# Down projection of a two-layer streaming encoder: the last 8 of 22 inner tiles by seven products on pairs of outputs

## The chip, the cores and the metric

The program runs on one core of a Trainium2 chip. The core has a matrix engine (TensorE, PE in the profile, with its weight loads shown apart as PEld), a vector engine (VectorE, DVE), a scalar engine (ScalarE, ACT), a general engine (GpSimd, POOL) and a queue engine that issues most transfers (SyncE, SP). The metric is the device time of one launch in microseconds, the median of several runs.

## The reference, cut to what matters

The reference is one step of a two-layer encoder trunk for 512 prompt tokens and 32 sample tokens, so 544 tokens in all. Each layer ends with a gated feed-forward block and a layer norm:

```python
D_MODEL = 1024
D_FF = 2816
gate, up = jnp.split(x @ lw['w_up'], 2, axis=-1)
x = layer_norm(ALPHA * x + (jax.nn.silu(gate) * up) @ lw['w_down'], lw['ln2_g'], lw['ln2_b'])
```

The change touches the product with `w_down`: 2816 inner rows (22 tiles of 128) by 1024 outputs (8 tiles of 128), for 544 tokens, once in each of the two layers.

## The kernel before

Features lie on the partitions and the 544 tokens along the free axis, in two halves of 272. Every fp32 operand of a large product is split into a high and a low part (`hh`, `hl` for the hidden rows, `whi`, `wlo` for weights), and a product is three matmuls: high by high weight, low by high weight, high by low weight. ACT writes each high part with a copy that rounds, and DVE subtracts it from the source for the low part.

Weights go through the kernel in units. SP loads a unit into one of four slots (`raw`), ACT writes `whi` (`next_hi`), DVE writes `wlo` (`next_lo`), both into one of two buffers, PE uses them (`wide`, line 887) and counts `w_used`. PE waits for the unit's `w_lo`, ACT waits for `w_used` of the unit two before. Each engine works through its own instructions strictly in the order in which they are written out, so where a step stands in the text of an engine decides when it can begin.

The up projection before it computes 17 pairs of gate and up columns by a seven-product scheme (`pair_products`, line 1320): inner halves and token halves make a 2 by 2 by 2 block product, and seven block products of 12 matmuls each replace eight. `weight_sum` and `weight_lo` on DVE and `weight_hi` and `keep` on ACT feed it, with eight weight slots. The front of the layer has the same scheme with four slots (`front_product`, line 1290).

In the last of the 17 pairs, ACT and DVE already split the hidden rows (`h_hi`, `h_lo`, in the lists named `tail`). The last gated rows come out of `pair_h` on DVE, after the last of the seven products; behind it DVE splits the last eight hidden tiles.

The down projection then takes 24 units per layer: eight outputs, each in three units of 8, 8 and 6 inner tiles (`DOWN`). After an output DVE adds the result to the scaled residual (`residual`, of which `early_center` and `add_to_sum` prepare the layer norm), ACT squares it and multiplies it by the norm's gain, and POOL adds the squares up. After the first unit of output 1 PE makes an early estimate of the mean (`early_mean`, line 1262). In the last layer PE also turns gained rows ahead of time (`rows_ahead`) and the closing norm ends the program.

Of the kernel before, what the change touches and what calls it, by code (L numbers as in the profile page):

```python
# [25 lines left out]
F32R = mybir.dt.float32r  # L26
# [48 lines left out]
DOWN = [(0, 8), (8, 8), (16, 6)]  # L75
# [200 lines left out]
def program(nc, A, OUT, ctx):  # L276
# [54 lines left out]
    xs = at_off("xs", 65280, [P, OF_PAIR, 2, 4 * HALF])  # L331
    yr = at_off("yr", 0, [P, KD, T], F32R)
# [61 lines left out]
    for s in range(RAW):  # L394
# [10 lines left out]
        "xb_sum": 8, "xb_hi": 4 + OF_PAIR, "xb_lo": 4 + OF_PAIR, "wt_sum": 3 * (FRONT + PAIRS), "wt_hi": OF_PAIR * (FRONT + PAIRS),  # L405
        "wt_lo": OF_PAIR * (FRONT + PAIRS), "pr_done": OF_PAIR * (FRONT + PAIRS), "pr_kept": 4 * (FRONT + PAIRS), "pr_lin": 3 * (FRONT + PAIRS),
# [13 lines left out]
        "up_lin": 2 * STD_F, "up_sig": STD_F, "up_gate": STD_F, "up_h": STD_F, "h_hi": KF, "h_lo": KF,  # L420
# [151 lines left out]
    def block_source(i):  # L572

        name = PRODUCTS[i][:3]
        return x_quarter(int(name[1]) - 1, int(name[2]) - 1) if name[0] == "x" else block_sum(i)

# [166 lines left out]
    def _(sp):  # L743
# [17 lines left out]
        for l in layers():  # L761
# [48 lines left out]
            def pair_read(l, n):  # L810

                p = (n - RAW - U_PAIRS) // 2
                if 0 <= p < PAIRS:
                    sp.wait_ge(*at("wt_lo", l, OF_PAIR * (p + 1)))
                    passed(sp, "sp")
                return not 0 <= p < PAIRS
# [4 lines left out]
            for c in range(8):  # L821
                for j, (k0, kn) in enumerate(DOWN):
                    n = U_DN + 3 * c + j
                    load(l, n, raw3(n, kn, P), w_dn[l, c, :, k0:k0 + kn, :], first=pair_read(l, n))
# [17 lines left out]
    def _(pe):  # L842
# [414 lines left out]
        def early_mean(layer, which, name):  # L1257

            pe.wait_ge(*tile_freed(name, layer))
# [217 lines left out]
        for l in layers():  # L1477
# [185 lines left out]
            for c in range(8):  # L1663
                for j, (k0, kn) in enumerate(DOWN):
                    n = U_DN + 3 * c + j
# [6 lines left out]
                    wide(dst, n, kn, hh, hl, k0=k0, start=j == 0, stop=j == 2,  # L1672
                         ready=(lambda a: at("h_lo", l, (k0 + a) // 2 * 2 + 2)) if c == 0 else None).then_inc(*inc("w_used"))
                    if c == 1 and j == 0:
                        early_mean(l, 1, "dn0")
                    if l == LAST and c == 7 and j < 2:
                        rows_ahead(l, j)
            if l == LAST:
                last_norm(l)
            else:  # L1680
                norm_groups(l, 1)
                assert ngroup[0] == GROUPS, ngroup
                assert ntile[0] == TILES, (ntile, TILES)
# [3 lines left out]
    def _(act):  # L1687
# [40 lines left out]
        def next_hi(l, n):  # L1728
# [17 lines left out]
            elif U_DN <= n < UNITS:  # L1746
                hi_part(l, n, width=DOWN[(n - U_DN) % 3][1] * P)
            else:
                hi_part(l, n)
# [138 lines left out]
        def last_norm(l):  # L1888
            last_square(l, "dn7")
            act.wait_ge(*end_at("vector", "var"))  # L1890
            for dst, name in ((small[:, 70:75], "std"), (token_stats[:, :, 1], "std_hi"), (token_stats[:, :, 65], "std_hi2")):
# [67 lines left out]
        for l in layers():  # L1959
# [439 lines left out]
            for q in range(2, AHEAD):  # L2399
                weight_hi(l, q)  # L2400
            tail = {1: [(h_hi, 0), (h_hi, 2)], 2: [(h_hi, 4), (next_hi, U_DN)], 3: [(h_hi, 6)], 4: [(h_hi, 8), (h_hi, 10), (next_hi, U_DN + 1)],
                    5: [(h_hi, 12)], 6: [(h_hi, 14), (h_hi, 16), (h_hi, 18), (h_hi, 20)]}
            def split_h(i):

                for step, n in tail[i]:
# [31 lines left out]
            for n in range(U_DN, UNITS):  # L2437
                c, j = divmod(n - U_DN, 3)
                if U_DN < n < UNITS - 1 or n == UNITS - 1 and l < LAST:
                    next_hi(l, n + 1)  # L2440
                if l == LAST and (c, j) == (1, 1):
                    act.wait_ge(S_("gain_load"), 192)
                    copy(gain_split[0:SPREAD, 0:512], gain_rows[0])
                    copy(gain_split[0:SPREAD, 512:1024], gain_rows[1]).then_inc(*end_inc("scalar", "gain_hi"))
                if j == 0 and c == 1:
                    early_mean(l, 1)
                    if l < LAST:
                        gain_columns(1)
                if j == 2:
                    for k in ((0, 1) if c == 0 else (c + 1,) if c < 7 else ()):  # L2450
                        residual_of(l, k)
                    for k in ((0, 1) if c == 2 else (c - 1,) if c > 2 else ()):
                        square(l, 1, k)
                        if l == LAST:
                            gained(l, k)
                        else:
                            gained_hi(1, k)
# [7 lines left out]
    def _(dve):  # L2465
# [13 lines left out]
        def next_lo(l, n):  # L2479
# [26 lines left out]
            elif U_DN <= n < UNITS:  # L2506
                lo_part(l, n, width=DOWN[(n - U_DN) % 3][1] * P)
# [17 lines left out]
        def scaled_hi(l, k):  # L2525

            dve.wait_ge(*at("res_a", l, k + 1))
            dve.scalar_tensor_tensor(y[:, k, :], f32(xh[:, k, :]), ALPHA, y[:, k, :], ALU.mult, ALU.add).then_inc(*inc("res_b"))

# [97 lines left out]
        def last_norm(l):  # L2627
# [6 lines left out]
            tt(mean_sq, mean, mean, ALU.mult).then_inc(*end_inc("vector", "mean_sq"))  # L2634
            dve.tensor_scalar(token_stats[:, :, 0], mean, -1.0, None, ALU.mult).then_inc(*end_inc("vector", "mean_hi"))
# [105 lines left out]
        for l in layers():  # L2741
# [664 lines left out]
            for j in range(2 * STD_F - 1):  # L3406
# [10 lines left out]
                for step, i in x_steps.get(j, ()):  # L3417
# [9 lines left out]
                    5: [(h_lo, 12), (next_lo, U_DN + 1)], 6: [(h_lo, 14), (h_lo, 16), (h_lo, 18), (h_lo, 20)]}  # L3427
# [34 lines left out]
            for i in range(1, OF_PAIR):  # L3462
# [4 lines left out]
                for step, n in tail[i]:  # L3467
                    step(l, n)
            for c in range(8):
                for j in range(3):  # L3470
                    if (c, j) not in ((0, 0), (7, 2)) or (c, j) == (7, 2) and l < LAST:
                        next_lo(l, U_DN + 3 * c + j + 1)
                    if l == LAST and (c, j) == (1, 1):
                        dve.wait_ge(*end_at("scalar", "gain_hi"))
                        tt(gain_split[64:66, 0:512], gain_rows[0][64:66], f32(gain_split[64:66, 0:512]), ALU.subtract)
                        tt(gain_split[64:66, 512:1024], gain_rows[1][64:66], f32(gain_split[64:66, 512:1024]), ALU.subtract).then_inc(*end_inc("vector", "gain_lo"))
                    if (c, j) == (1, 2):
                        early_center(l, 1, 0)
                        if l < LAST:
                            gain_columns(l, 1)  # L3480
                    if l < LAST and j == 1:
                        for k in {3: (0, 1), 4: (2,), 5: (3,), 6: (4,), 7: (5,)}.get(c, ()):
                            gained_lo(l, 1, k)
                    if l < LAST and (c, j) == (7, 2):
                        gained_lo(l, 1, 6)
                    if (c, j) == (6, 2):
                        early_center(l, 1, 7)
                residual(l, 1, c, f"dn{c}", used_unit(l, U_DN + 3 * c + 2))
# [7 lines left out]
    def _(pool):  # L3496
# [17 lines left out]
        for l in layers():  # L3514
# [50 lines left out]
            if l == LAST:  # L3565
                pool.wait_ge(*at("h_lo", l, KF))
# [3 lines left out]
                pool.memset(f32(token_stats), 0.0).then_inc(S_("gain_zero"), 1)  # L3570
                pool.wait_ge(S_("gain_zero"), 3)
# [41 lines left out]
```

## Time and profile before

| what | value |
|---|---|
| median of 3 runs | 1970.7 us (1969.81 to 1974.7) |
| profiled execution, span | 1971.2 us |
| busy PE, PEld | 1941.0 us (98%), 1855.7 us (94%) |
| busy DVE, ACT, POOL | 1355.2 us (69%), 889.4 us (45%), 85.4 us (4%) |
| down projection, layer 0 and layer 1 | from 849.08 us, from 1817.81 us; the second ends at 1955.69 us |

The profiled execution's own time is its span, 1971.2 us from the first to the last instruction; nothing lies around it in the record. It is 0.5 us above the median of the runs. A matmul's recorded duration includes its way through the array, so in a dense stream the distance from start to start is what it costs, not the duration.

### The profile page before, as it was taken

How to read it: one execution, taken by the hardware profiler on the slowest of the kernel's cores; microseconds unless marked ns; L12 is line 12 of the kernel's file. 1: busy time of each engine (PE TensorE's matmuls, PEld its weight loads, DVE VectorE, ACT ScalarE, POOL GpSimd, SP SyncE). 2: the span in 40 equal slices, each digit the busy share in tenths (PEclk: the TensorE clock that was granted, in tenths of full speed). 3: DMA queues.
4: the chain of work that ended last, by engine and by line, in shares of the span. 5: the costliest groups of instructions: out<-in, count | busy, mean ns of one | idle time of the engine just before them, and what ended most of it. 6: DMA issues, size and time to landing. Idle time of an engine off the chain costs nothing. (4 is left out here: it accounts for less than half of the span.)

```text
span 1971.2 us, 42968 instructions
## 1 busy us (share of the span) xinstructions
PE 1941.0 (98%) x17826; PEld 1855.7 (94%) x17826; DVE 1355.2 (69%) x2241; ACT 889.4 (45%) x1596; POOL 85.4 (4%) x100
## 2 busy tenths in 40 slices
PE   7999999999999999999999999999999999999998
PEld 6899998988999999999988999988989999999998
DVE  5688737773379998863468876477625899889432
ACT  5464145443344455553356522354433454556322
POOL 2000001000010000000010000010000200000100
PEclk9999999999999999999999999999999999999999
DMA  5233313121232233333323332232213222333321
GB/s 171 75 99 82 82 43 107 53 67 44 65 98 86 78 99 103 108 89 89 92 76 93 80 91 66 61 90 57 72 31 97 86 86 76 107 108 94 90 89 54
DMA packets 288272, 164.29 MB, mean 83 GB/s; under 512 B 9096, under 2 KB 279920, under 8 KB 288080
## 3 DMA queue, kind: packets, MB, share of 16 engines
q1 hardware_dynamic: 284048, 152.07, 27.8%
q0 software_dynamic: 3552, 8.36, 1.4%
q8 instruction: 142, 2.33, 0.5%
q10 hardware_dynamic: 480, 1.13, 0.2%
q14 instruction: 50, 0.41, 0.1%
HBM read 156.86 MB, written 4.66 MB: 82 GB/s over the span
## 5 line engine op out<-in xcount | busy, mean ns | idle before, releaser
L2467 DVE TENSOR_TENSOR wlo<-raw,whi 128x1024 fp32r<-128x1024 f32 (+2 forms) x372 | 325.7, 883 | 286.1 <-ACT whi L1689 284.8
L1689 ACT ACTIVATE whi<-raw 128x512 fp32r<-128x512 f32 (+1 forms) x371 | 287.7, 783 | 431.9 <-PE acc L887 361.9
L887 PE MATMUL acc<-xh,whi 128*128 128x272 f32 x992 | 228.0, 311 | 3.5 <-DVE xl L2467 3.1
L887 PE MATMUL acc<-xl,whi 128*128 128x272 f32 x992 | 204.9, 288 | 0.0
L887 PE MATMUL acc<-xh,wlo 128*128 128x272 f32 x992 | 204.7, 288 | 0.0
L887 PEld LDWEIGHTS acc<-xh,whi 128*128 128x128 f32 x992 | 156.0, 188 | 19.4 <-issue 14.0
L887 PEld LDWEIGHTS acc<-xh,wlo 128*128 128x128 f32 x992 | 155.9, 189 | 0.0
L887 PEld LDWEIGHTS acc<-xl,whi 128*128 128x128 f32 x992 | 155.8, 188 | 0.0
L1320 PE MATMUL ring<-xb,whi 128*128 128x272 f32 x768 | 146.4, 288 | 2.2 <-ACT xf L1689 2.1
L887 PE MATMUL acc<-hh,whi 128*128 128x272 f32 x704 | 146.8, 290 | 0.0
L887 PE MATMUL acc<-hl,whi 128*128 128x272 f32 x704 | 145.2, 287 | 0.0
L887 PE MATMUL acc<-hh,wlo 128*128 128x272 f32 x704 | 145.1, 287 | 0.0
L1320 PEld LDWEIGHTS ring<-xb,whi 128*128 128x128 f32 x768 | 120.5, 188 | 3.1 <-DVE wlo L2467 2.5
L887 PEld LDWEIGHTS acc<-hl,whi 128*128 128x128 f32 x704 | 111.0, 188 | 0.0
L1320 PE MATMUL ring<-xb,wlo 128*128 128x272 f32 x384 | 110.7, 288 | 0.0
L887 PEld LDWEIGHTS acc<-hh,whi 128*128 128x128 f32 x704 | 110.0, 188 | 0.5 <-DVE wlo L2467 0.3
L887 PEld LDWEIGHTS acc<-hh,wlo 128*128 128x128 f32 x704 | 109.9, 188 | 0.0
L1689 ACT ACTIVATE xf<-ring 128x272 f32<-128x272 f32 x120 | 47.6, 397 | 95.8 <-PE ring L1320 91.9
L3512 POOL TENSOR_TENSOR sq<-sq 128x544 f32<-128x544 f32 x24 | 41.5, 1729 | 980.6 <-ACT sq L1769 980.6
L873 PE MATMUL acc<-xh,whi 128*128 128x272 f32 (+1 forms) x384 | 81.1, 293 | 0.0
L873 PE MATMUL acc<-xh,wlo 128*128 128x272 f32 (+1 forms) x384 | 79.8, 289 | 0.0
L873 PE MATMUL acc<-xl,whi 128*128 128x272 f32 (+1 forms) x384 | 79.5, 288 | 0.0
(514 smaller groups left out, 4573.1 us busy)
## 6 DMA issues: line engine op xcount, KB each, us to landing
raw<-in_w_in_dram SPq DMA_DIRECT2D x104, 512.0 KB, 4.0
raw<-in_w_up_dram SPq DMA_DIRECT2D x88, 512.0 KB, 4.0
raw<-in_w_down_dram SPq DMA_DIRECT2D x32, 512.0 KB, 4.1
raw<-in_w_o_dram SPq DMA_DIRECT2D x16, 512.0 KB, 4.1
raw<-in_w_down_dram SPq DMA_DIRECT2D x16, 384.0 KB, 3.5
raw<-in_w_pc_dram SPq DMA_DIRECT2D x16, 256.0 KB, 2.8
raw<-in_w_pb_dram SPq DMA_DIRECT2D x16, 256.0 KB, 2.7
raw<-in_w_pa_dram SPq DMA_DIRECT2D x16, 256.0 KB, 2.7
```

Source lines behind the costliest of these rows:

```text
L873: last = pe.matmul(dst[:, at_:at_ + x1 - x0], wq[:, k * P:(k + 1) * P], x[:, k, x0:x1], start=k == 0 and q == 0, stop=k == KD - 1 and q == 2)
L887: last = pe.matmul(dst[:, b * 512:b * 512 + HALF], w[:, c:c + P], x[:, k0 + a, b * HALF:(b + 1) * HALF], start=start and a == 0 and q == 0 ...
L1320: last = pe.matmul(dst[:, 0:HALF], w[:, k * P:(k + 1) * P], block_of(i, part)[:, k, :], start=first and k == 0 and r == 0, stop=k == 3 and ...
L1689: return act.activation(dst, src, ACT.Copy)
L2467: return dve.tensor_tensor(out, a, b, op)
L3512: pool.tensor_tensor(sq[:, 0, :], sq[:, 1 + (k - 1) % 2, :], sq[:, 0, :], ALU.add).then_inc(*inc("sq_sum"))
```

## The change

The first 14 inner tiles stay as they were, in two units of 8 and 6 tiles for each output (`DIRECT`). The last 8 inner tiles of two neighbouring outputs are computed together by seven block products: four pairs of outputs, each pair with two weight units of 8 tiles. The order of the twelve events is written out in `DOWN_ORDER`: three direct outputs, then pairs and direct outputs in turn, then two direct outputs.

The hidden rows of the last 8 tiles are no longer split tile by tile. In their place DVE makes four block sums from them (128 by 1088 elements each) and ACT and DVE split seven blocks, during direct outputs 0, 1 and 2. Per pair, DVE makes three weight sums and seven low parts, ACT seven high parts and four copies out of PSUM (`down_keep`), and DVE five additions into the residual (`down_add`). The weight slots are the four halves of the two buffers. The norm's preparation moves: the early mean from output 1 to output 3, the centring and the sums behind it, and the gains of the first rows to the last two outputs, since the blocks lie where the next layer's input is written. The diff, cut to its core:

```diff
-DOWN = [(0, 8), (8, 8), (16, 6)]
+DIRECT = [(0, 8), (8, 6)]
+K_DIRECT = 14
+DOWN_ORDER = [("direct", 0), ("direct", 1), ("direct", 2), ("pair", 0), ("direct", 3), ("pair", 1),
+              ("direct", 4), ("pair", 2), ("direct", 5), ("pair", 3), ("direct", 6), ("direct", 7)]
...
 # SP
+                p = down_pair_of(n - RAW)
+                if p is not None:
+                    sp.wait_ge(*at("wt_lo", l, OF_PAIR * (PAIRS + p + 1)))
...
 # PE
+        def down_products(layer, p):
+            for i, b in enumerate((DOWN_A, DOWN_C, DOWN_A, DOWN_B, DOWN_A, DOWN_B, DOWN_A)):
+                pe.wait_ge(*at("wt_lo", layer, OF_PAIR * (PAIRS + p) + i + 1))
+                if p == 0:
+                    pe.wait_ge(*at("xb_lo", layer, OF_PAIR + H_ORDER.index(i) + 1))
+                if i in (0, 1, 3):
+                    bank_unused(layer, b)
+                    if p > 0:
+                        pe.wait_ge(*down_added(layer, p - 1, 5 if i == 0 else 3))
+                else:
+                    pe.wait_ge(*at("pr_kept", layer, 4 * (PAIRS + p) + {2: 1, 4: 2, 5: 3, 6: 4}[i]))
+                w1, w2 = down_weights(i)
+                first = i in (0, 1, 3)
+                for k in range(4):
+                    for r, (w, part) in enumerate(((w1, 0), (w1, 1), (w2, 0))):
+                        last = pe.matmul(bank[b][:, 0:HALF], w[:, k * P:(k + 1) * P], h_part(i, part)[:, k, :],
+                                         start=first and k == 0 and r == 0, stop=k == 3 and r == 2, skip_group_check=True)
+                last.then_inc(*inc("pr_done"))
...
-                    if c == 1 and j == 0:
+                    if c == 3 and j == 0:
                         early_mean(l, 1, "dn0")
...
 # ACT
-                    5: [(h_hi, 12)], 6: [(h_hi, 14), (h_hi, 16), (h_hi, 18), (h_hi, 20)]}
+                    5: [(h_hi, 12)]}
...
+            for e, (kind, c) in enumerate(DOWN_ORDER):
+                n = U_DN + 2 * e
+                if kind == "pair":
+                    down_weight_hi(c, 2)
+                    down_weight_hi(c, 3)
+                    down_keep(c, 0)
+                    down_weight_hi(c, 4)
+                    down_keep(c, 1)
+                    down_weight_hi(c, 5)
+                    down_keep(c, 2)
+                    down_weight_hi(c, 6)
+                    act.sem_inc(*inc_by("w_hi", 2))
+                    down_keep(c, 3)
+                    unit_done(c, 4)
+                    next_hi(l, n + 2)
+                    if c == 1:
+                        square(l, 1, 0)
+                        square(l, 1, 1)
+                    elif c == 2:
+                        square(l, 1, 2)
+                        square(l, 1, 3)
+                    elif c == 3:
+                        square(l, 1, 4)
+                    unit_done(c, 6)
+                    continue
                 if e > 0:
                     next_hi(l, n + 1)
+                if c == 0:
+                    residual_of(l, 0)
+                    residual_of(l, 1)
+                    h_block_hi(0)
+                    h_block_hi(1)
...
+                if e + 1 < len(DOWN_ORDER) and DOWN_ORDER[e + 1][0] == "pair":
+                    down_weight_hi(DOWN_ORDER[e + 1][1], 0)
+                    down_weight_hi(DOWN_ORDER[e + 1][1], 1)
+                elif n + 2 < UNITS or not last:
+                    next_hi(l, n + 2)
...
 # DVE
-                    5: [(h_lo, 12), (next_lo, U_DN + 1)], 6: [(h_lo, 14), (h_lo, 16), (h_lo, 18), (h_lo, 20)]}
+                    5: [(h_lo, 12), (next_lo, U_DN + 1)]}
...
+            def h_block_sum(i):
+                if i == H_S3:
+                    a, b, op = h_quarter(0, 0), h_quarter(1, 0), ALU.subtract
+                elif i == H_S2:
+                    a, b, op = h_quarter(1, 1), h_quarter(1, 0), ALU.subtract
+                    dve.wait_ge(*at("pr_done", l, OF_PAIR * PAIRS))
+                elif i == H_S1:
+                    a, b, op = h_source(2), h_quarter(0, 0), ALU.add
+                else:
+                    a, b, op = h_quarter(0, 1), h_source(2), ALU.subtract
+                if i > 0:
+                    dve.wait_ge(*at("xb_sum", l, 4 + min(i, 2)))
+                dve.wait_ge(*at("pr_h", l, 2 * PAIRS))
+                tt((h_quarter(1, 0), h_source(2), h_source(4), h_source(6))[i], a, b, op).then_inc(*inc("xb_sum"))
...
+            for e, (kind, c) in enumerate(DOWN_ORDER):
+                n = U_DN + 2 * e
+                if kind == "pair":
+                    down_weight_lo(c, 2)
+                    down_weight_lo(c, 3)
+                    down_weight_lo(c, 4)
+                    down_weight_lo(c, 5)
+                    down_add(c, 1)
+                    down_weight_lo(c, 6)
+                    dve.sem_inc(*inc_by("w_lo", 2))
+                    down_add(c, 2)
+                    next_lo(l, n + 2)
+                    down_add(c, 3)
+                    down_add(c, 4)
+                    down_add(c, 5)
+                    continue
+                if e > 0:
+                    next_lo(l, n + 1)
+                if c == 0:
+                    for i in (H_S3, H_S2, H_S1, H_S4):
+                        h_block_sum(i)
+                    h_block_lo(0)
+                    h_block_lo(1)
+                elif c == 1:
+                    h_block_lo(2)
+                    h_block_lo(3)
+                elif c == 2:
+                    h_block_lo(4)
+                    h_block_lo(5)
+                elif c == 3:
+                    for k in (0, 1):
+                        centered_sum(l, 1, k)
...
+                if e + 1 < len(DOWN_ORDER) and DOWN_ORDER[e + 1][0] == "pair":
+                    p = DOWN_ORDER[e + 1][1]
+                    down_weight_lo(p, 0)
+                    down_weight_sum(p, 0)
+                    down_weight_lo(p, 1)
+                    down_weight_sum(p, 1)
+                    down_weight_sum(p, 2)
+                elif n + 2 < UNITS or not last:
+                    next_lo(l, n + 2)
+                if c == 1:
+                    h_block_lo(6)
...
+                if c < 5:
+                    residual_tile(l, c)
+                else:
+                    if c < 7:
+                        dve.wait_ge(*down_added(l, c // 2, 5 if c % 2 else 3))
+                    residual(l, 1, c, f"dn{c}", used_unit(l, n + 1))
```

## Rows read from the trace of the kernel before

**Rows 1.** Head of the page: span, busy time of each engine, granted clock in 40 slices.

```profile
span 1971.2 us, 42968 instructions
PE 1941.0 (98%) x17826; PEld 1855.7 (94%) x17826; DVE 1355.2 (69%) x2241; ACT 889.4 (45%) x1596; POOL 85.4 (4%) x100
```

**Rows 2.** Chain that ended last, around the second down projection: start, length, what.

```profile
1805.91 12.07 PE ring L1320 x96
1840.80 0.92 PE ring L1262 x4
...
1841.72 99.46 PE acc L887 x792
```

**Rows 3.** Waits of PE in the whole program: us in total, times, longest.

```profile
PE acc L1290 <- DVE wlo L2467: 1.8, 2, 1.0
...
PE acc L887 <- DVE wlo L2467: 0.2, 1, 0.2
```

**Rows 4.** Busy time of each engine during the second down projection.

```profile
1817.81:1955.69 137.88, 137.88 (x1099) 137.41 (x1097) 53.39 (x58) 44.98 (x58) 15.66 (x21) 1.00 0.24 70
```

**Rows 5.** Timeline around the start of the second down projection: start, duration, what.

```profile
1817.81 0.42 PE L887 MATMUL acc<-hh,whi 128*128 128x272 f32 x2
...
1823.82 0.43 DVE L2467 TENSOR_TENSOR hid<-gs,hid 128x272 f32<-128x272 f32 x1
1824.17 4.89 DVE L2467 TENSOR_TENSOR hl<-hid,hh 128x1088 fp32r<-128x1088 f32 x4
1828.98 0.95 DVE L2467 TENSOR_TENSOR wlo<-raw,whi 128x768 fp32r<-128x768 f32 x1
...
1829.98 0.52 PE L887 MATMUL acc<-hh,whi 128*128 128x272 f32 x2
```

**Rows 6.** Timeline at the start of the first down projection.

```profile
849.08 0.42 PE L887 MATMUL acc<-hh,whi 128*128 128x272 f32 x2
...
855.09 0.44 DVE L2467 TENSOR_TENSOR hid<-gs,hid 128x272 f32<-128x272 f32 x1
```

**Rows 7.** Groups by shape, 1560 to 1700 us: busy us, mean ns, idle before.

```profile
L2467 DVE TENSOR_TENSOR xs<-y 128x1088 f32<-128x1088 f32 x2 | 2.6, 1286 | 0.0
L2467 DVE TENSOR_TENSOR wlo<-raw,whi 128x1024 fp32r<-128x1024 f32 x11 | 13.4, 1218 | 0.2 <-ACT whi L1689 0.2
L2467 DVE TENSOR_TENSOR wlo<-raw,whi 128x512 fp32r<-128x512 f32 x9 | 5.9, 683 | 0.0
L2467 DVE TENSOR_TENSOR y<-y,acc 128x544 f32<-128x544 f32 x3 | 2.1, 709 | 0.0
L2467 DVE TENSOR_TENSOR gs<-xf,ring 128x272 f32<-128x272 f32 x6 | 2.6, 431 | 0.1
...
L1689 ACT ACTIVATE whi<-raw 128x1024 fp32r<-128x1024 f32 x11 | 11.7, 1062 | 18.5 <-PE acc L873 14.1 <-PE acc L887 4.1 <-ACT rs L1689 0.2
L1689 ACT ACTIVATE xf<-ring 128x272 f32<-128x272 f32 x21 | 8.3, 395 | 17.0 <-PE ring L1320 15.1 <-DVE gs L2467 1.9
```

**Rows 8.** Granted clock (third number from the end) in three stretches, and two matmul rows.

```profile
20.59 0.49 PE L887 MATMUL acc<-xh,whi 128*128 128x272 f32 x2 [2.98 <-DVE xl L2467]
...
304.00:306.00 2.00, 2.00 (x16) 1.85 (x16) 0.86 (x2) 1.63 (x4) 0.00 (x0) 0.90 0.04 8
...
312.00:314.00 2.00, 2.00 (x9) 1.59 (x9) 1.06 (x1) 0.28 (x1) 0.00 (x0) 0.89 0.74 256
...
1964.73 0.62 PE L1409 MATMUL ring<-xh,xl 66*32 66x128 f32 x16
...
1967.50:1968.00 0.50, 0.00 (x0) 0.00 (x0) 0.00 (x0) 0.00 (x0) 0.00 (x0) 0.91 0.97 377
1968.00:1968.50 0.50, 0.00 (x0) 0.00 (x0) 0.00 (x0) 0.00 (x0) 0.00 (x0) 0.50 1.02 393
```

**Rows 9.** Timeline of a POOL addition and the DVE addition beside it.

```profile
1933.16 1.75 POOL L3512 TENSOR_TENSOR sq<-sq 128x544 f32<-128x544 f32 x1 [15.21 <-ACT sq L1769]
...
1933.71 1.77 DVE L2467 TENSOR_TENSOR ysum<-ysum,y 128x544 f32<-128x544 f32 x1
```

**Rows 10.** DMA issues: size of each, median us from issue to landing.

```profile
raw<-in_w_down_dram SPq DMA_DIRECT2D x32, 512.0 KB, 4.1
```

More of the change, by code:

```diff
@@ L820, in _ @@
                 load(l, n, raw3(n, KD, P), w_up[l, j, f], first=pair_read(l, n))
[L821 to L824, printed above, removed]
+            for e, (kind, c) in enumerate(DOWN_ORDER):
+                for j in range(2):
+                    n = U_DN + 2 * e + j
+                    if kind == "pair":
+                        load(l, n, raw3(n, KD, P), w_dn[l, 2 * c + j, :, K_DIRECT:KF, :], first=pair_read(l, n))
+                    else:
+                        k0, kn = DIRECT[j]
+                        load(l, n, raw3(n, kn, P), w_dn[l, c, :, k0:k0 + kn, :], first=pair_read(l, n))
             for n in range(2 if l < LAST else 0):
@@ L1257, in early_mean @@
         def early_mean(layer, which, name):
-            pe.wait_ge(*tile_freed(name, layer))
+            pe.wait_ge(*(down_added(layer, 0, 5) if which else tile_freed(name, layer)))
             for b in range(2):
@@ L2436, in _, with h_block_hi @@
                     pair_sigmoid(l, PAIRS - 1)
-            for n in range(U_DN, UNITS):
-                c, j = divmod(n - U_DN, 3)
-                if U_DN < n < UNITS - 1 or n == UNITS - 1 and l < LAST:
-                    next_hi(l, n + 1)
[L2441 to L2445, printed above, removed]
-                    early_mean(l, 1)
[L2447 to L2457, printed above, removed]
+            def h_block_hi(i):
+                if i == 0:
+                    act.wait_ge(*at("pr_done", l, OF_PAIR * PAIRS))
+                    act.wait_ge(*at("pr_lin", l, 3 * PAIRS))
+                if h_sum_of(i) is None:
+                    act.wait_ge(*at("pr_h", l, 2 * PAIRS))
+                else:
+                    act.wait_ge(*at("xb_sum", l, 4 + h_sum_of(i) + 1))
+                copy(h_part(i, 0), h_source(i)).then_inc(*inc("xb_hi"))
@@ new lines, in down_weight_hi @@
+            def down_weight_hi(p, i):
+                q, n = OF_PAIR * (PAIRS + p), down_unit(p)
+                name = PRODUCTS[i]
+                if name in WEIGHT_TERMS:
+                    act.wait_ge(*at("wt_sum", l, 3 * (PAIRS + p) + WEIGHT_TERMS[name]))
+                else:
+                    loaded(l, n + (i == OF_PAIR - 1))
+                if i < 4:
+                    act.wait_ge(*used_unit(l, n - (2 if i < 2 else 1)))
+                else:
+                    act.wait_ge(*at("pr_done", l, q + {4: 0, 5: 2, 6: 3}[i] + 1))
+                copy(down_weights(i)[0], down_source(p, i)).then_inc(*inc("wt_hi"))
@@ L3466, in _ @@
                     pair_h(l, p)
-                for step, n in tail[i]:
+                for step, n in tail.get(i, ()):
                     step(l, n)
[L3469 to L3482, printed above, removed]
-                            gained_lo(l, 1, k)
[L3484 to L3488, printed above, removed]
@@ new lines, in h_block_lo, with down_weight_sum @@
+            def h_block_lo(i):
+                dve.wait_ge(*at("xb_hi", l, OF_PAIR + H_ORDER.index(i) + 1))
+                dve.wait_ge(*at("xb_sum", l, 8))
+                tt(h_part(i, 1), h_source(i), f32(h_part(i, 0)), ALU.subtract).then_inc(*inc("xb_lo"))
+            def down_weight_sum(p, n):
+                r = down_raw(p)
+                w11, w21, w12, w22 = (r[:, 512 * c:512 * c + 512] for c in range(4))
+                q, g = OF_PAIR * (PAIRS + p), 3 * (PAIRS + p)
+                if n == 0:
+                    for u_ in range(2):
+                        k = down_unit(p) + u_
+                        dve.wait_ge(S_(f"load{k % RAW}"), l * PER[f"load{k % RAW}"] + LOAD_AT[k])
+                    dve.wait_ge(*at("wt_lo", l, q + 1))
+                    earlier = r.rearrange("p (b c) -> p b c", b=2)[:, :, 0:512]
+                    later = r[:, 1024:2048].rearrange("p (b c) -> p b c", b=2)
+                    tt(earlier, later, earlier, ALU.subtract).then_inc(*inc("wt_sum"))
+                elif n == 1:
+                    dve.wait_ge(*at("wt_sum", l, g + 1))
+                    if p > 0:
+                        dve.wait_ge(*at("wt_lo", l, q - OF_PAIR + 3))
+                    tt(rs[:, 0:512], w22, w11, ALU.subtract).then_inc(*inc("wt_sum"))
+                else:
+                    dve.wait_ge(*at("wt_sum", l, g + 2))
+                    dve.wait_ge(*at("wt_lo", l, q + 2))
+                    tt(w21, w21, rs[:, 0:512], ALU.subtract).then_inc(*inc("wt_sum"))
```

207 lines of the change are left out of this document (191 added, 16 removed).

## Prediction

> **What bounds the kernel now.** The head of the page comes first [rows 1]: TensorE is busy for 1941.0 of 1971.2 us. As busy time of pipelined matmuls can hide pauses, the next view is PE's waits: over the whole program they hold only a few microseconds outside the start, and the down projections contribute 0.2 us [rows 3]. The chain that ended last says the same: 792 down matmuls follow each other in 99.46 us, without a pause [rows 2]. So a matmul of 272 columns costs 99.46/792 = 0.1256 us, and the up projection's seven-product matmuls cost the same, 12.07/96 = 0.1257 us [rows 2]. In the second down projection DVE is busy for 53 us and ACT for 45 us of 137.88 us [rows 4]. PE sets the time there; DVE and ACT matter only where something of theirs comes late.
>
> **What is removed.** A pair of outputs needs 2 outputs x 8 tiles x 3 parts x 2 halves = 96 matmuls for the last 8 tiles, and seven products of 12 are 84. That is 12 fewer, in four pairs and two layers 96 fewer: 96 x 0.1256 = 12.06 us. This part is sure, since the three-matmul form is kept and the weight is loaded anew for each matmul in both forms.
>
> **What is added.** By the groups [rows 7] DVE gets, per layer, 4 sums and 7 low parts of 1088 elements at 1.29 us in place of 4 low parts of tiles (+9.0 us), 28 low parts of 512 at 0.68 and sums of 1024, 512 and 512 for each of four pairs at 1.22 + 0.68 + 0.68, in place of 8 units of 1024 at 1.22 (+19.6 us), and 20 additions of 0.43 to 0.71 us (+10.9 us). 53 us become some 93 of 132. ACT's 45 become some 65. Neither becomes the bound by its total; the question is their order.
>
> **The start of the down projection.** Here something is late. In the second layer direct output 0 starts at 1817.81 and the last gated rows leave DVE at 1823.82 + 0.43 = 1824.25 [rows 5]; nothing ahead of them changes. Before, four low parts (4.89 us, so 1.22 from start to start) and a weight low part followed, and the weights of the third unit were ready at 1829.93, when PE, with 96 matmuls to do from 1817.81 (12.06 us), had just run dry: it went on at 1829.98 [rows 5]. So this place already has no slack. Now output 0 has 84 matmuls and is over at 1817.81 + 84 x 0.1256 = 1828.36. Output 1 needs the low part of its first unit, and DVE's text puts four block sums and two block low parts ahead of it. From 1824.25: the first two sums, each of which needs the one before, 2 x (1.29 + 0.04); the third 1.22; the fourth, waited for in full, 1.29 + 0.04; two low parts 1.22 each; the weights' low part 1.22; PE's start 0.05. The 0.04 is an estimate of the step between dependent instructions (the 0.05 is 1829.98 - 1829.93 [rows 5]). Together 8.96 us, so output 1 starts at 1833.21, and PE waits 4.85 us. ACT is not late: its high parts end long before. In the first layer the same points are 849.08, 855.53 and 859.63 [rows 6]; 855.53 + 8.96 = 864.49, a wait of 4.86 us. The old pause (1829.98 - 1829.87, about 0.12) goes, in both layers. Queued behind on DVE are only the first residual addition and the next low part, which then has all of the first unit of output 1 (48 matmuls, 6.03 us) to be ready.
>
> **A pair in steady state.** A product takes 12 x 0.1256 = 1.507 us. The slot of product 4 is that of product 0, and those of 5 and 6 are those of 2 and 3, so their weights have 4.5, 3.0 and 3.0 us to be split, against 0.62 (ACT, an estimate from 1.06 us for 1024) + 0.68 plus two short copies: enough. The tight place is the next direct unit. Its buffer is free when product 4 ends, at 5 x 1.507 + 0.2 = 7.73 us of the pair. Then ACT does a copy out of PSUM (0.3 from start to start) and 1.06, DVE 1.22, with 0.04 at each step: ready at 10.5 us of 10.55. I take 0; if it fails by one instruction of DVE it costs up to 0.7 us at each of eight places (the rival below).
>
> **Into a pair.** Weights 0 and 1 have 4.5 us during the second unit of the direct output; DVE needs 0.68 + 1.22 + 0.68 + 0.68 + 0.68 for these and the sums. That fits behind outputs 2 and 4. During output 3 PE makes the early mean (0.92 us [rows 2], before and after), and DVE centres rows only after that: some 2.2 us of additions, then 3.9 us of weights, then a residual addition and the low part for product 2, which comes out about 0.2 us too late. Behind output 5 a whole residual step (three additions of 0.71) delays the same low part by as much. I take 0.35 us per layer, with bounds of 0 and 2 (all three additions uncovered).
>
> **Hidden work.** A weight load lands in 4.1 us [rows 10]. A pair's slots come free about 3 us before its end and are needed some 9 us later, so loads stay covered; if two share bandwidth, 8.2 us, they just are. Gains and squares move into outputs 6 and 7, 21 us with little other work for ACT; rows turned ahead need the first four gains only after the first unit of output 7. The closing norm stays behind the last matmul as it was.
>
> **The clock.** The wait of 4.85 us may cost more than itself. After the program's last matmul (ends 1965.35) the granted clock fell between 1967.5 and 1968.0 from 2.4 to 1.2 GHz, about 2.5 us later; a wait of 2.98 us at the start was followed by matmuls at the usual distance; and in a stretch with little dense work the clock was low from about 305.8 to 312.2 us [rows 8]. So in 4.85 us it can fall. Afterwards each microsecond at 1.2 GHz loses half a microsecond of work. Bounds per wait: 0, and 6.4/2 = 3.2 us. A dense stream follows, unlike that stretch, so I take 1.0. The Trainium skill (TensorE: Matmul & The Clock Gate, Why this matters for your kernels) says that long idle gaps between bursts of matmuls put the engine back to half rate; that speaks for the fall, and the trace agrees only at the program's end.
>
> **The sum.** -12.06 (matmuls) - 0.24 (old pauses) + 9.71 (4.85 + 4.86) + 0.70 (into pairs) + 2.0 (clock) = +0.1 us on the profiled execution's 1971.2. The median lies 0.5 below that span, so 1970.8 us: the same, within the 0.3% (5.9 us) that a measurement here can tell from no change.
>
> **Rivals.**
> *The clock pays in full.* It falls in both waits and stays low as long as in the longest row: 3.2 us each, 4.4 us over the likeliest, 1975.2. For it speaks the fall 2.5 us after the last matmul; against it the dense work behind. Still within 0.3%. Chance 0.12.
> *The wait does not come about,* because the vector work ahead of it is shorter or sooner than the rows say, or most of it is covered. Then -12.06 - 0.24 + 0.7 = -11.6, some 1959; with half of the wait, about 1965. Against it: DVE ran without a pause through this place before, and all six instructions have rows. Chance 0.08, faster.
> *The handover from a pair to the next direct unit fails.* Its slack is 0.05 us, and one late instruction moves it. POOL adds squares during pairs 1 to 3, and a DVE addition beside such an addition took 1.77 us in place of 0.72 [rows 9]; some five instances per layer, up to 1.05 us each, cost 10.5 us: 1981. It decides from 0.6 us at each of ten. Against it: DVE's low part starts before the square's result reaches POOL. The Trainium skill (SBUF — State Buffer, SBUF: two separate sides) says that whichever of the two engines starts first keeps their common port for its whole instruction, which would make POOL the one to wait; the row shows only the opposite case. The front's seven products with four slots, where PE waited for weights twice in twelve pairs [rows 3], also speak against it. Chance 0.13, slower.
>
> **How the numbers follow.** Likeliest 0.67, own range 1967 to 1974; with the clock case 0.79 lie within 0.3%. Faster by over 0.3%: 0.08; slower: 0.13. The range takes in the first two cases, with 0 to 3.2 us of clock per wait, 0 to 2 us per layer into pairs and some two microseconds on the first wait: 1964 to 1977, leaving out the far ends of the other two.
>
> **What would show it.** 96 fewer matmuls in the down projections; one wait of PE of 4 to 5 us per layer at the first unit of output 1, put down to DVE's low part of weights; before it on DVE four sums and two low parts of 1088; no wait over 0.5 us at the entrance of a pair; under 0.2 us behind it; the granted clock at or after 1830 us tells the clock term. The prediction is wrong if PE runs into output 1 without a pause (then faster), or if the waits repeat at each pair (then slower).

## The result, and the profile after

The changed kernel takes 1978.4 us (median of 8 runs, 1975.6 to 1979.5), beside 1971.3 us of the kernel before on the same chip (8 runs, 1969.8 to 1974.7): ratio 1.0028, 95% interval 1.0020 to 1.0037. The medians lie 7.0 us apart; the ratio puts the difference at 5.5 us (3.9 to 7.3), just inside the 0.3% that the prediction took as no change. Forecast was 0.1 us more. 1978.4 lies 1.4 us above the range given; on the forecast's own base the ratio makes it 1976.2 (1.0028 x 1970.7), near the range's upper end.

The head of the page after, to be read beside [rows 1]:

```profile
span 1976.9 us, 43180 instructions
PE 1936.5 (98%) x17730; PEld 1850.2 (94%) x17730; DVE 1432.4 (72%) x2360; ACT 919.8 (47%) x1674; POOL 85.6 (4%) x99
```

PE has 17730 matmuls, 96 fewer, and DVE 77 us more to do. PE is still busy for 98% of the span, so the page alone doesn't tell where the saving went. PE's waits do (us in total, times, longest), beside [rows 3]:

```profile
PE acc L973 <- DVE wlo L2674: 9.0, 2, 4.5
...
PE acc L1376 <- DVE wlo L2674: 1.4, 2, 0.7
...
PE ring L1426 <- DVE wlo L2674: 0.7, 2, 0.3
```

The first row is new: twice 4.5 us, once in each layer. The last is new too: line 1426 is a block product of a pair. The timeline shows what was late, here at the start of the second down projection, beside [rows 5]:

```profile
1827.51 0.43 DVE L2674 TENSOR_TENSOR hid<-gs,hid 128x272 f32<-128x272 f32 x1
1827.98 1.29 DVE L2674 TENSOR_TENSOR hid<-hid 128x1088 f32<-128x1088 f32 x1
...
1830.09 1.04 ACT L1805 ACTIVATE whi<-raw 128x1024 fp32r<-128x1024 f32 x1
...
1832.08 0.41 PE L973 MATMUL acc<-hh,wlo 128*128 128x272 f32 x2
...
1833.29 1.29 DVE L2674 TENSOR_TENSOR hidr<-hid,hsr 128x1088 fp32r<-128x1088 f32 x1
1834.50 1.28 DVE L2674 TENSOR_TENSOR hidr<-hid,xh 128x1088 fp32r<-128x1088 f32 x1
1835.70 1.22 DVE L2674 TENSOR_TENSOR wlo<-raw,whi 128x1024 fp32r<-128x1024 f32 x1
...
1836.97 0.78 PE L973 MATMUL acc<-hh,whi 128*128 128x272 f32 x2 [4.47 <-DVE wlo L2674]
1837.55 0.66 PE L973 MATMUL acc<-hl,whi 128*128 128x272 f32 x2
1838.00 0.65 PE L973 MATMUL acc<-hh,wlo 128*128 128x272 f32 x2
```

ACT has the high part of the weights ready at 1831.13. DVE works through four sums and two low parts with no pause over 0.11 us, comes to the low part of the weights at 1835.70, and PE, out of work after the matmuls that began at 1832.08, goes on at 1836.97. The last two rows show the second loss: two matmuls stand 0.45 us from the next two (1837.55 to 1838.00), where two cost 2 x 0.1256 = 0.25. The granted clock (third number from the end) says why, around 1837 us and at the same place of the first layer:

```profile
863.00:864.00 1.00, 0.00 (x0) 0.00 (x0) 1.00 (x2) 1.00 (x2) 0.00 (x0) 1.00 0.00 0
864.00:866.00 2.00, 0.14 (x1) 0.14 (x1) 2.00 (x3) 0.86 (x2) 0.00 (x0) 0.56 0.00 0
866.00:868.00 2.00, 2.00 (x9) 2.00 (x10) 2.00 (x3) 0.00 (x0) 0.00 (x0) 0.50 0.45 121
...
870.00:871.00 1.00, 1.00 (x6) 1.00 (x5) 0.00 (x0) 0.00 (x0) 0.00 (x0) 0.50 1.03 310
871.00:872.00 1.00, 1.00 (x9) 1.00 (x9) 0.00 (x0) 0.00 (x0) 0.00 (x0) 0.96 0.12 34
...
1837.00:1839.00 2.00, 2.00 (x9) 2.00 (x10) 2.00 (x3) 0.00 (x0) 0.00 (x0) 0.51 0.39 101
...
1840.00:1841.00 1.00, 1.00 (x9) 1.00 (x8) 0.82 (x1) 0.00 (x0) 0.00 (x0) 0.77 0.61 175
```

0.50 is 1.2 GHz. In the first layer the clock falls at about 864.2 (0.56 over two microseconds) during the wait, and is back at 2.4 GHz at about 871.1, 5.2 us after PE went on at 865.86; in the second it falls at about 1837.0 and is back at 1840.5. In the low stretches a matmul stands 0.227 us behind the one before, in place of 0.1256, so some 45% of the time is lost. Added up over the distances from PE's start to the clock's return it is 2.42 + 1.63 = 4.05 us; 0.1 of each is the first distance after a pause, which is longer at full clock too.

The two down projections take 135.73 and 138.97 us, beside 133.76 in the first layer (982.84 - 849.08) and 137.88 in the second [rows 4]: 3.06 us more. Distances from start to start beyond 0.1256 us for each matmul give the parts: -12.06 (96 matmuls), -0.43 (old pauses, 0.21 in each layer), +9.28 (the waits, 4.64 each), +1.77 (pauses at the entrance of pairs 1 and 3: 0.59 and 0.29 in each layer), +4.05 (clock) = +2.6. Some 0.4 us more are spread thin: away from the waits the matmuls of the changed kernel stand 0.1258 us apart on average in the first layer, 0.1256 before. The other 2.6 us of the 5.7 between the spans lie outside the down projections: 1.58 ahead of the first, 0.42 between the two, 0.64 behind the last matmul of the second. The code there is nearly untouched, not wholly: a wait for the last pair stands ahead of the norm between the layers, and two more in the closing norm.

### The profile page after: what moved, and what is told of

Read it like the earlier page. It is cut to its first block and busy times, and to the rows that moved or that the text cites. A ratio compares the mean times of both kernels' runs of the same rounds, so it can differ in the third digit from the quotient of the medians.

```text
span 1976.9 us, 43180 instructions
## 1 busy us (share of the span) xinstructions
PE 1936.5 (98%) x17730; PEld 1850.2 (94%) x17730; DVE 1432.4 (72%) x2360; ACT 919.8 (47%) x1674; POOL 85.6 (4%) x99
## 3 DMA queue, kind: packets, MB, share of 16 engines
q10 hardware_dynamic: 480, 1.13, 0.2%
HBM read 156.86 MB, written 4.66 MB: 82 GB/s over the span
## 5 line engine op out<-in xcount | busy, mean ns | idle before, releaser
L2674 DVE TENSOR_TENSOR wlo<-raw,whi 128x512 fp32r<-128x512 f32 (+4 forms) x404 | 340.4, 850 | 217.7 <-ACT whi L1805 216.2
L1805 ACT ACTIVATE whi<-raw 128x512 fp32r<-128x512 f32 (+3 forms) x403 | 299.8, 753 | 346.3 <-PE acc L973 266.7
L973 PE MATMUL acc<-hh,whi 128*128 128x272 f32 x448 | 95.5, 295 | 9.0 <-DVE wlo L2674 9.0
L973 PE MATMUL acc<-hl,whi 128*128 128x272 f32 x448 | 94.0, 291 | 0.0
L973 PE MATMUL acc<-hh,wlo 128*128 128x272 f32 x448 | 93.6, 291 | 0.0
L973 PEld LDWEIGHTS acc<-hh,whi 128*128 128x128 f32 x448 | 71.6, 192 | 9.6 <-DVE wlo L2674 9.4
L1406 PE MATMUL ring<-xb,xh 128*128 128x272 f32 x576 | 77.2, 288 | 0.0
L1406 PEld LDWEIGHTS ring<-xb,xh 128*128 128x128 f32 x576 | 74.2, 188 | 0.0
```

The source lines that it names most:

```text
L973: last = pe.matmul(dst[:, b * 512:b * 512 + HALF], w[:, c:c + P], x[:, k0 + a, b * HALF:(b + 1) * HALF], start=start and a == 0 and q == 0 ...
L1805: return act.activation(dst, src, ACT.Copy)
L2674: return dve.tensor_tensor(out, a, b, op)
```

## The experiments

Theory: DVE's order puts six block instructions ahead of one low part of weights; the wait that this makes takes nine of the twelve microseconds saved, and the clock's fall behind it takes four more. Rivals: the clock costs no more than the 2.0 us forecast and the loss lies elsewhere; or DVE simply has too much to do, so that a wait removed comes up again at another place. The ratios below are to the kernel before, timed beside each experiment; differences to the changed kernel are taken between ratios.

**Weights first.** Both engines split the weights of output 1 as soon as their buffer is free, DVE after the first block sum; the calls that stood behind output 0 go.

```diff
 # ACT, direct output 0
+                    next_hi(l, n + 2)
                     h_block_hi(0)
                     h_block_hi(1)
...
 # DVE, direct output 0
-                    for i in (H_S3, H_S2, H_S1, H_S4):
+                    h_block_sum(H_S3)
+                    next_lo(l, n + 2)
+                    for i in (H_S2, H_S1, H_S4):
                         h_block_sum(i)
                     h_block_lo(0)
-                    h_block_lo(1)
 # DVE, direct output 1
+                    h_block_lo(1)
...
 # ACT and DVE, behind a direct output
-                elif n + 2 < UNITS or not last:
+                elif c > 0 and (n + 2 < UNITS or not last):
```

> In direct output 0 the weights of output 1 go ahead of three block sums and of the block parts, on DVE and on ACT, and one block low part moves into output 1. Theory: the two waits of the changed kernel (4.64 us of excess distance on PE in each layer) and the slow matmuls behind them (about 2.6 and 1.8 us in its two layers) vanish, 13.7 us together: 1978.4 - 13.7 = 1964.7, faster than the kernel before; PE goes from output 0 into output 1 without a pause and the granted clock stays at 2.4 GHz there. Rival one, the clock cost only the 2.0 us of the prediction and the rest of the loss lies elsewhere: 1967.1. Rival two, DVE has no room and the wait turns up again at the second unit of output 1 or at the entrance of the first pair: 1972 or more.

Measured: 1965.7 us, ratio 0.9959 (0.9945 to 0.9972), so 13.6 us less than the changed kernel (0.69% of 1972). In the second layer the low part now starts 7.4 us after the start of the down projection in place of 13.9 (timeline), and both down projections keep 2.4 GHz throughout (windows: length, busy PE, PEld, DVE, ACT, POOL, granted clock):

```profile
1820.42 1.29 DVE L2675 TENSOR_TENSOR hid<-hid 128x1088 f32<-128x1088 f32 x1
...
1821.63 1.22 DVE L2675 TENSOR_TENSOR wlo<-raw,whi 128x1024 fp32r<-128x1024 f32 x1
...
1822.76 1.28 DVE L2675 TENSOR_TENSOR hs<-hid 128x1088 f32<-128x1088 f32 x1
```

```profile
850.25:978.87 128.62, 128.27 (x1014) 127.66 (x1013) 97.74 (x125) 60.30 (x98) 8.82 (x6) 1.00 0.34 93
1814.22:1946.89 132.67, 132.31 (x1050) 131.58 (x1048) 91.37 (x118) 60.19 (x97) 16.04 (x20) 1.00 0.27 74
```

128.62 and 132.67 us are 13.4 less than in the changed kernel, which is the two waits and the clock (9.28 + 4.05). The timing alone would not decide it: the rival's 1967.1 is a ratio of 0.997, at the interval's edge. Against the kernel before they are 10.35 less, where -12.06 - 0.43 + 1.77 = -10.72 was to be had; the 0.4 us spread thin are here again. No wait turned up elsewhere although DVE does as much as before the edit: its order was the matter, not its load.

**Low parts behind.** Only half of the cause is removed.

```diff
                     for i in (H_S3, H_S2, H_S1, H_S4):
                         h_block_sum(i)
+                    next_lo(l, n + 2)
                     h_block_lo(0)
                     h_block_lo(1)
...
-                elif n + 2 < UNITS or not last:
+                elif c > 0 and (n + 2 < UNITS or not last):
```

> Only the two block low parts go behind the weights' low part; the four block sums stay ahead. By the rows of the changed kernel the weights are then ready 2.4 us sooner, and PE waits about 2.2 us per layer in place of 4.6: 4.9 us less. Theory: in so short a wait the clock does not fall, so the slow matmuls behind it go too: 1978.4 - 4.9 - 4.4 = 1969.1. Rival, the clock falls with any wait of some microseconds, and its cost goes with the length of the wait: about 1971.5; or its cost stays whole: 1973.5.

Measured: 1969.0 us, ratio 0.9981 (0.9972 to 0.9990), 9.3 us less than the changed kernel, as the theory has it. PE's timeline in the second layer:

```profile
1826.32 0.41 PE L973 MATMUL acc<-hh,wlo 128*128 128x272 f32 x2
1828.62 0.52 PE L973 MATMUL acc<-hh,whi 128*128 128x272 f32 x2 [1.89 <-DVE wlo L2674]
1828.97 0.41 PE L973 MATMUL acc<-hl,whi 128*128 128x272 f32 x2
1829.22 0.42 PE L973 MATMUL acc<-hh,wlo 128*128 128x272 f32 x2
```

After a wait of 1.89 us the matmuls stand 0.25 us apart at once: no fall, in neither layer. So here the second half of the wait cost more than itself: 2.6 us of distance in each layer, and the clock's two behind it. That a wait of this length is always free does not follow from these two. Near 1030 us every profile has a wait of 2.05 us in a dense stream of matmuls of 512 columns, in code that is the same in all kernels; in seven of the ten profiles, one of the kernel before among them, the clock fell as PE went on or up to 1.4 us after it. Here it is in the changed kernel:

```profile
1034.46 0.51 PE L993 MATMUL ring<-whi,xh 128*128 128x512 f32 x1 [2.05 <-DVE wlo L2674]
...
1035.56 0.63 PE L993 MATMUL ring<-whi,xh 128*128 128x512 f32 x1
1035.98 0.63 PE L993 MATMUL ring<-whi,xl 128*128 128x512 f32 x1
```

0.42 us lie between the last two, where 0.23 is usual in that stream.

**Two more sums.** The wait is made longer.

```diff
                         h_block_sum(i)
+                    for r in range(2):
+                        tt(sq[:, 2 * r:2 * r + 2, :].rearrange("p a (b t) -> p (a b) t", b=2), h_source(2), h_quarter(0, 0), ALU.add)
                     h_block_lo(0)
```

> Two more additions of 128 x 1088 elements are made by DVE ahead of the block low parts, into a buffer that nobody reads: the wait grows by 2 x 1.21 us per layer, 4.84 us together. Theory: the clock falls once, at about the same point after the last matmul, so PE finds it low when it starts, and the stretch at 1.2 GHz is as long as before or a little longer: 1978.4 + 4.8 = 1983.2, up to 1985. Rival, the slow stretch goes with the length of the wait: half as much again, 1985.5 or more. Rival two, the place is covered and the wait is not what counts: 1978.4.

Measured: 1983.5 us, ratio 1.0053 (1.0039 to 1.0066), 4.9 us above the changed kernel: the two waits grew by 2.2 us each, and the clock's cost by little, as the trace shows (the rival's 1985.5 lies within the ratio's interval). In the second layer (windows):

```profile
1838.00:1839.00 1.00, 0.00 (x0) 0.00 (x0) 1.00 (x2) 0.00 (x0) 0.00 (x0) 0.74 0.00 0
1839.00:1841.00 2.00, 0.97 (x4) 0.97 (x5) 2.00 (x3) 0.00 (x0) 0.00 (x0) 0.50 0.00 0
...
1845.00:1846.00 1.00, 1.00 (x9) 1.00 (x8) 0.00 (x0) 0.00 (x0) 0.00 (x0) 0.84 0.19 54
```

The clock falls at about 1838.5, PE goes on at 1840.03, and the clock is back at 1845.3: by the distances 2.5 us lost; in the first layer 2.7. Together that is 5.1 us, against 4.1 and 4.5 in the two profiles of the changed kernel, where half as much again would be over 6. Part of a low stretch that begins early in a long wait passes while PE waits anyway.

**The engine kept busy.** Same wait, but PE works through it on products that nobody reads.

```diff
+                    if c == 1 and j == 0:
...
+                        for r in range(34):
+                            pe.matmul(bank[DOWN_C][:, 0:HALF], hh[:, r % 8, 0:P], hh[:, r % 8, HALF:T],
+                                      start=True, stop=True, skip_group_check=True)
                     unit_ready(l, n)
```

> The wait stays as it is, but during it PE makes 34 matmuls of 272 columns (4.27 us) whose result nobody reads, in a bank that is unused then. Theory: the granted clock stays at 2.4 GHz and the matmuls of output 1 follow each other at 0.1256 us from the first, so that the slow stretches (2.6 and 1.8 us) go: 1978.4 - 4.4 = 1974.0. Rival, the clock is no part of the loss, or what falls there is owed to something else than the idle engine: 1978.4, with the slow matmuls still in the trace.

Measured: 1971.4 us, ratio 0.9993 (0.9984 to 1.0002). PE's timeline and the two down projections:

```profile
1826.85 4.37 PE L1780 MATMUL ring<-hh 128*128 128x272 f32 x34
1831.50 0.52 PE L973 MATMUL acc<-hh,whi 128*128 128x272 f32 x2 [0.28 <-DVE wlo L2681]
1831.86 0.41 PE L973 MATMUL acc<-hl,whi 128*128 128x272 f32 x2
```

```profile
849.42:982.81 133.39, 132.77 (x1048) 131.94 (x1047) 97.88 (x125) 60.30 (x98) 8.80 (x6) 1.00 0.33 90
1816.30:1953.76 137.46, 136.83 (x1085) 135.88 (x1083) 91.55 (x118) 60.19 (x97) 16.04 (x20) 1.00 0.26 71
```

Output 1 begins as late as in the changed kernel (4.65 us after PE was done with output 0, 1826.85 to 1831.50), but at full clock: 270.85 us for both, against 274.70 and 275.16 in the two profiles of the changed kernel (the second is the next experiment). So the clock alone costs 3.9 to 4.3 us here. The timed difference, 0.30% to 0.35%, is 6 to 7 us. Some 0.6 us of it lie behind the down projections (see "What no term had" below); with the intervals of both ratios, some 2 us either way, the rest agrees, if narrowly.

**The changed kernel and the kernel before, once more**, neither with an edit, for what repeats.

> The changed kernel once more, without an edit, to see what of its loss repeats. Theory: the two waits of 4.64 us at direct output 1 and a fall of the clock behind each repeat, and the ratio is 1.0028 again within its interval; the stretches at 1.2 GHz outside the down projections (near 21, 304, 1034, 1277 us) sit elsewhere or are of other lengths, so that the parts of the span outside the down projections differ by a microsecond or two. Rival: these outer stretches repeat to the tenth, so that some of the loss outside the down projections belongs to the change.

> The kernel before once more, for a second profile of it. Theory: its down projections take 133.8 and 137.9 us again with no fall of the clock in them, and its stretches at 1.2 GHz elsewhere (near 305 and 1272 us) are of other lengths or places than in the first profile. Rival: they repeat to the tenth.

Measured: 1977.8 us, ratio 1.0023 (1.0013 to 1.0032), and a single 1974.7 us for the kernel before, beside a median of 1973.5 of its other runs. Down projections of the changed kernel, then, from the other trace, of the kernel before:

```profile
849.24:984.57 135.33, 130.49 (x1015) 129.65 (x1014) 97.93 (x125) 60.30 (x98) 8.81 (x6) 0.97 0.33 89
1821.02:1960.85 139.83, 134.99 (x1050) 134.03 (x1048) 91.57 (x118) 60.18 (x97) 16.04 (x20) 0.98 0.25 70
```

```profile
850.48:984.24 133.76, 133.76 (x1063) 133.43 (x1062) 59.51 (x66) 44.49 (x59) 8.84 (x6) 1.00 0.31 89
1819.51:1957.39 137.88, 137.88 (x1098) 137.40 (x1096) 53.42 (x58) 45.05 (x58) 15.70 (x21) 1.00 0.24 70
```

The kernel before repeats its down projections to the hundredth. In the changed kernel the waits repeat (4.66 and 4.65), and the clock cost this time 2.0 and 2.5 us, since it fell at other moments of the waits. Of the loss outside, the 1.58 us ahead of the down projection does not repeat: the first one starts at 850.66 and 849.24 in the changed kernel, at 849.08 and 850.48 in the kernel before. The stretches at 1.2 GHz there lie differently in each profile: near 304 us the clock was low for 10.2 us in one profile of the changed kernel, for 3.4 in the other, and for 6.8 in both of the kernel before. Between the down projections the means are 835.9 and 835.1 us, a difference within what single profiles show (833.5 to 836.5).

**Residuals behind.** What is left at the entrance of pairs 1 and 3 goes too.

```diff
 # on top of the first experiment; DVE, pair
                     down_weight_lo(c, 2)
                     down_weight_lo(c, 3)
+                    if c == 1:
+                        residual_tile(l, 3)
+                    elif c == 3:
+                        residual(l, 1, 5, "dn5", used_unit(l, n - 1))
                     down_weight_lo(c, 4)
...
 # DVE, direct output
+                if c in (3, 5):
+                    continue
                 if c < 5:
                     residual_tile(l, c)
```

> The kernel with the weights of output 1 first, and in addition the residual steps of direct outputs 3 and 5 go behind the low parts for products 2 and 3 of the pair that follows. Theory: the pauses at the entrance of pair 1 (0.59 us on PE in each layer) and pair 3 (0.29) vanish, 1.8 us together: 1965.7 - 1.8 = 1963.9 on the scale of the earlier call (ratio 0.995). Rival: the pauses come from ACT's high part or from the weight sums, and stay: ratio 0.9959; or the residual steps delay the low part for product 4: 1967 or more.

Measured: 1963.3 us, ratio 0.9946 (0.9933 to 0.9960). The down projections, now with PE busy from end to end:

```profile
849.65:977.57 127.92, 127.92 (x1014) 127.62 (x1013) 97.89 (x125) 60.41 (x98) 8.81 (x6) 1.00 0.34 94
1813.07:1945.04 131.97, 131.97 (x1051) 131.54 (x1049) 91.56 (x118) 60.29 (x97) 16.06 (x20) 1.00 0.27 74
```

1.40 us less than in the first experiment; 0.16 us remain at pair 1 in each layer. The windows show it, not the timing: the rival's ratio, 0.9959, lies within the interval. Against the kernel before the down projections are 11.75 us shorter, nearly the whole price of 96 matmuls. This is the fastest version of the study: about 10.6 us, 0.54%, below the kernel before.

**A late handover.** One addition is put ahead of the next unit's weights in every pair.

```diff
 # on top of the first experiment; DVE, pair
-                    next_lo(l, n + 2)
                     down_add(c, 3)
+                    next_lo(l, n + 2)
                     down_add(c, 4)
```

> The kernel with the weights of output 1 first, and in addition one residual addition (0.71 us) goes ahead of the low part for the next direct unit in every pair. The rows of the changed kernel show 0.23 us between the end of that low part and PE's start at seven of eight places (0.08 at the eighth). Theory: the low part comes about 0.7 us later, PE waits about 0.5 us at each of eight places: 1965.7 + 4.0 = 1969.7 (ratio 0.998), and the clock stays up. Rival one: DVE has idle time there that takes it up, and nothing changes: 1965.7 (0.9959). Rival two: the lateness is handed on to the second unit too: 1973 (1.000).

Measured: 1970.2 us, ratio 0.9987 (0.9977 to 0.9996), 5.5 us above the first experiment. PE's waits now have this row, and DVE's timeline in pair 0 of the second layer shows the addition waiting for its own product first:

```profile
PE acc L973 <- DVE wlo L2675: 3.6, 8, 0.4
```

```profile
1855.31 0.72 DVE L2675 TENSOR_TENSOR y<-y,ring 128x544 f32<-128x544 f32 x1 [0.55 <-PE ring L1426]
1855.95 1.22 DVE L2675 TENSOR_TENSOR wlo<-raw,whi 128x1024 fp32r<-128x1024 f32 x1
```

The listed 3.6 us are PE's idle time; from start to start each of the eight places costs 0.71 us, 5.7 us together. The theory holds, with the size a third too low. The place that one of the rivals of the prediction named is real, and the changed kernel just clears it.

## Why the prediction was right or wrong

**The saving: right.** 96 matmuls are gone, and where nearly nothing stands in the way (residuals behind) 11.75 us come back, of 12.06 and the old pauses. These are 0.43 us by the distances, not 0.24, as the matmul after a pause stands 0.1 us farther from the next. The 0.2 us that the prediction read from [rows 3] are not these pauses: that wait lies at 27.98 us, near the program's start.

**The wait at output 1: right, in place, cause and size.** From the end of the last gated rows (1827.51 + 0.43 = 1827.94) to PE's start it is 9.03 us, against the 8.96 summed up; the waits cost 4.64 us in each layer against 4.85 and 4.86. The terms as listed add to 8.92, not 8.96. What made the wait shorter stands ahead of the chain: "nothing ahead of them changes" was wrong. The low part of the second unit, now 6 tiles wide, comes before the last gated rows, so these came 6.16 us after the start in place of 6.44:

```profile
1825.54 0.95 DVE L2674 TENSOR_TENSOR wlo<-raw,whi 128x768 fp32r<-128x768 f32 x1
```

Before, its place had 1024 columns and 1.21 us. The first two experiments show that the order made the waits: the second moves DVE's low part alone and takes 2.6 us from each, the first moves ACT's high part with it and takes the whole.

**The clock: the mechanism right, the term mis-sized.** "A dense stream follows, unlike that stretch, so I take 1.0" is the step that failed. It cost 2.4 and 1.6 us in one profile, 2.0 and 2.5 in the other, so 4.1 and 4.5 against 2.0; the bound of 3.2 per wait held (it came from a stretch read as 6.4 us long, which is 6.8 in the trace, and from half a microsecond lost in each, where the trace has 0.45), and the rival in which the clock pays nearly in full was closer than the forecast. The dense stream did not shorten the low stretch. The stretch is not tied to PE's going on: in the six waits of over 4 us the fall came 2.0 to 5.1 us after the last matmul ended, and what is paid is some 45% of what then remains of it. The Trainium skill (TensorE: Matmul & The Clock Gate, Part 1) says that the gate's observation runs free of the program, so that the point of change varies; the six falls agree.

**Into a pair: right in place, too low.** 0.35 us per layer was taken, and 0.88 came (0.59 at pair 1, 0.29 at pair 3). The low part for product 2 was late at both, as argued, by more than the 0.2 us that the chain of durations gave at pair 1.

**From a pair to the next direct unit: right.** No wait at any of eight places; the low part ended 0.23 us ahead of PE's start at seven of them and 0.08 at one, against 0.05 taken. Pair 0 of the second layer:

```profile
1868.83 1.23 DVE L2674 TENSOR_TENSOR wlo<-raw,whi 128x1024 fp32r<-128x1024 f32 x1 [0.41 <-ACT whi L1805]
...
1870.29 0.41 PE L973 MATMUL acc<-hh,whi 128*128 128x272 f32 x2
```

The rival that POOL's additions beside it break this did not come about: the DVE instructions that took long in the trace after (additions of 272 columns at 0.97 to 1.13 us in place of 0.43, a low part of 768 columns at 1.78) come behind that low part and hold nothing up.

**What no term had.** The terms with their measured sizes give +2.6, the down projections show +3.06; in the second pair of profiles they show +3.52. The ratios put the whole loss at 5.5 us (3.9 to 7.3) and 4.5 (2.6 to 6.3). What lies outside the down projections mostly moves from one execution to the next. One piece repeats: from the end of the second down projection to the end of the program it is 15.5 us in both profiles of the kernel before, and 16.0 to 16.2 in all of the changed one and its variants but the one with the engine kept busy (15.5). It lies in the issue of the output: SP's last three issues for the prompt rows took 2.67 us in the first profile after, 2.03 before and 2.02 with the engine kept busy. Why stays open; no run was aimed at it.

The text ahead of the prediction takes the profiled execution's own time for its span. In the later runs the own time is recorded, and it is 1.8 to 2.1 us above the span (1974.7 beside 1972.9 for the kernel before, 1979.0 beside 1976.9 for the changed one). The forecast was anchored on the median, so its number doesn't hang on that.

## What to carry to other kernels

When a change saves matmuls and gives another engine more to do, look first at the joint between two phases: what that engine's text puts ahead of the first operand that TensorE needs next decides, even where its total load is harmless. Price a wait of several microseconds of TensorE as the wait plus the slow matmuls behind it, here 4.64 + 2.1 us on average, and don't discount the second term for dense work that follows. A wait of 1.9 us cost only itself at two places, but one of 2.05 us elsewhere was followed by a low stretch in seven of ten profiles, so a short wait is cheaper, not safe. Compare the touched stretches, not only the ends: the down projections of the unchanged kernel agreed to 0.01 us between two profiles, while its whole span differed by 1.7.

## What the runs showed of the hardware

The moment at which the clock falls in a wait, and with it the price, varied between executions of the same program: in the first layer it fell 2.9 us after the last matmul ended in one, 2.0 in the other, in the second 4.5 and 3.0. Ahead of the program's last matmul the low stretches seen in ten profiles were between 3.4 and 10.2 us long, and one could begin as PE was just going on (1837.0, with PE's start at 1836.97) and still last 3.4 us in a dense stream. TensorE ran 34 products in each layer that nobody used, for 4.3 us, and the kernel got faster by them. A wait of 2.05 us was followed by a fall in seven of ten profiles, while two waits of 1.9 us in one profile were not.
